# Expert weight fills issued from two queues: the second expert's by ScalarE, the first one's by SyncE

### What is the reference?

```python
def moe_ffn(h, w_router, b_router, w_gate_up, b_gate_up, w_down, b_down):
    ...
    for e in range(N_EXPERTS):
        gu = ht @ w_gate_up[e] + b_gate_up[e]
        gate = jnp.minimum(gu[:, :D_EXPERT], SWIGLU_LIMIT)
        up = jnp.clip(gu[:, D_EXPERT:], -SWIGLU_LIMIT, SWIGLU_LIMIT)
        act = (up + 1.0) * (gate * jax.nn.sigmoid(SWIGLU_ALPHA * gate))
        y = y + combine[:, e:e + 1] * (act @ w_down[e] + b_down[e])
    return y.reshape(B, T, D)
```

### Which lines change?

SyncE's function for a fill is now shared. SyncE issues fills 0, 2, 4, ... of each job (the first expert's), and ScalarE issues fills 1, 3, 5, ... (the second expert's) on its own queue, between its activations. Fills 9 and 11 of a job are at the head of ScalarE's part of that job, fill 1 of the next job follows, and fills 3, 5 and 7 of the next job come after the sigmoids, after the copies for the down matmuls, and after the copies of the result. The fills of the first job up to fill 8 stay with SyncE. ScalarE's jobs are unrolled and looped so that the index of the expert is known in each. The slots, the waits of each fill on its slot and all the computation are the same.

```diff
+        def fill(eng, i, p, m, pair, fresh=False):
+            a, kind, q = job_fills[m]
+            s = slot_of(p, m)
+            if not fresh:
+                eng.wait_ge(spent[s], fills_before(i, p, m))
...
+            eng.dma_start(slot(s).rearrange("p (k n) -> p k n", k=nk), src).then_inc(landed[s], 16)
...
             def job(i, p, pair, last=False):
-                for m in range(JOB_FILLS - 2 if last else JOB_FILLS):
-                    expert_fill(i, p, m, pair)
+                for m in range(0, JOB_FILLS - 2 if last else JOB_FILLS, 2):
+                    fill(sp, i, p, m, pair)
                 if last:
                     for half in range(2):
-                        for m in range(JOB_FILLS - 2, JOB_FILLS):
-                            half_fill(i, p, m, pair, half)
+                        half_fill(sp, i, p, JOB_FILLS - 2, pair, half)
...
-            for m in range(RING, JOB_FILLS):
-                expert_fill(0, 0, m, 0)
+            expert_fill(0, 0, 10, 0)
...
-            def job(i, p):
+            def job(i, p, pair, following, last=False):
                 j = CYCLE * i + p
+                nxt = (i, p + 1) if p < CYCLE - 1 else (i + 1, 0)
+                def fetch(m):
+                    if following is not None:
+                        fill(act, *nxt, m, following)
+                fill(act, i, p, 9, pair)
+                if last:
+                    half_fill(act, i, p, 11, pair, 0)
+                    half_fill(act, i, p, 11, pair, 1)
+                else:
+                    fill(act, i, p, 11, pair)
+                fetch(1)
                 for a in range(2):
                     act.wait_ge(j_g, 2 * j + a + 1)
                     act.activation(sS[:, a, :], gS[:, a, :], ACT.Sigmoid, scale=ALPHA).then_inc(j_sg, 1)
+                fetch(3)
                 for a in range(2):
                     act.wait_ge(j_T, 2 * j + a + 1)
                     act.activation(actT[:, 4 * a:4 * a + 4, :], ps[a][:, :].rearrange("p (k s) -> p k s", k=4),
                                    ACT.Copy).then_inc(j_aT, 1)
+                fetch(5)
                 for a in range(2):
                     if a == 0:
                         act.wait_ge(j_D, j + 1)
                     else:
                         act.wait_ge(*down_end(i, p))
                     act.activation(yS[:, a, :], ps[4 + a][:, :], ACT.Copy).then_inc(j_y, 1)
+                fetch(7)
```

More of the change, by code:

```diff
@@ L429, in down_end, with half_fill @@
             return spent[slot_of(p, 11)], fills_before(i, p, 11) + 1
+        def fill(eng, i, p, m, pair, fresh=False):
[3 more added lines that the diff above has]
+                eng.wait_ge(spent[s], fills_before(i, p, m))
+            e = 2 * pair + a
+            view, nk = (gu_v, 2) if kind == "gu" else (dn_v, 4)
+            if isinstance(e, int):
+                src = view[e, q, :, :, :]
+            else:
+                src = view[bass.ds(e, 1), q, :, :, :].rearrange("e p k n -> p (e k) n")
+            eng.dma_start(slot(s).rearrange("p (k n) -> p k n", k=nk), src).then_inc(landed[s], 16)
+        def half_fill(eng, i, p, m, pair, half):
+            a, kind, q = job_fills[m]
+            s = slot_of(p, m)
+            if half == 0:
+                eng.wait_ge(spent[s], fills_before(i, p, m))
+            eng.dma_start(slot(s).rearrange("p (k n) -> p k n", k=4)[:, 2 * half:2 * half + 2, :],
+                          dn_v[2 * pair + a, q, :, 2 * half:2 * half + 2, :]).then_inc(landed[s] if half else s_half, 16)
         @block.sync
@@ L439, in expert_fill @@
             def expert_fill(i, p, m, pair, fresh=False):
[L441 to L460, removed]
+                fill(sp, i, p, m, pair, fresh)
             def job(i, p, pair, last=False):
-                for m in range(JOB_FILLS - 2 if last else JOB_FILLS):
-                    expert_fill(i, p, m, pair)
+                for m in range(0, JOB_FILLS - 2 if last else JOB_FILLS, 2):
+                    fill(sp, i, p, m, pair)
                 if last:
                     for half in range(2):
-                        for m in range(JOB_FILLS - 2, JOB_FILLS):
-                            half_fill(i, p, m, pair, half)
+                        half_fill(sp, i, p, JOB_FILLS - 2, pair, half)
             rows_out = out[0].rearrange("(t p) d -> p t d", p=P)
@@ L873, in job @@
                     act.activation(yS[:, a, :], ps[4 + a][:, :], ACT.Copy).then_inc(j_y, 1)
[L875 to L883, removed]
+                fetch(7)
+            job(0, 0, 0, 1)
+            with act.Fori(0, PAIRS // CYCLE - 1) as i:
+                for p in range(1, CYCLE):
+                    job(i, p, CYCLE * i + p, CYCLE * i + p + 1)
+                job(i + 1, 0, CYCLE * i + CYCLE, CYCLE * i + CYCLE + 1)
             for p in range(1, CYCLE):
-                job(PAIRS // CYCLE - 1, p)
+                job(PAIRS // CYCLE - 1, p, PAIRS - CYCLE - 1 + p, PAIRS - CYCLE + p)
+            job(PAIRS // CYCLE, 0, PAIRS - 1, None, last=True)
             act.wait_ge(s_flag, 1)
@@ L888, in _ @@
             with act.If(more > 0):
[L889 to L895, removed]
+                for m in (1, 3, 5, 7):
+                    fill(act, PAIRS // CYCLE, 1, m, 0)
+                for r in range(1, ROUNDS):
+                    with act.Fori(0, PAIRS // CYCLE) as i:
+                        for c in range(CYCLE):
+                            cycles, p = divmod(PAIRS * r + c, CYCLE)
+                            job(i + cycles, p, CYCLE * i + c, CYCLE * i + c + 1)
+                    cycles, p = divmod(PAIRS * r + PAIRS - 1, CYCLE)
+                    done = r == ROUNDS - 1
+                    job(cycles, p, PAIRS - 1, None if done else 0, last=done)
         @block.vector
```

### What did one profiled run look like?

How to read it: one execution, slowest core, us unless ns; L and a number is a source line. 1 busy time by engine, 2 the same in 40 slices (tenths; PEclk the granted TensorE clock), 3 DMA queues, 4 the chain that set the end, 5 groups by cost and what they waited for, 6 DMA issues and landing times.

```text
span 1306.6 us, 14092 instructions
## 1 busy us (share of the span) xinstructions
PE 1229.7 (94%) x5788; PEld 598.7 (46%) x5788; DVE 346.7 (27%) x673; ACT 157.8 (12%) x295; POOL 35.9 (3%) x65
## 2 busy tenths in 40 slices
PE   8999989999989999999989889999989889999988
PEld 7687887458543443333424233343424333333423
DVE  2747762221133121131202113031202113031202
ACT  3353221012220010000001000000001000000001
POOL 4100220000000000000000000000000000000000
PEclk9999999999979999999999999999999999999999
DMA  8634410280939999999999999999999999999996
GB/s 255 221 129 128 131 65 1 65 313 21 385 130 409 427 428 427 427 429 427 429 428 428 429 427 429 429 427 429 428 429 428 428 429 429 428 427 427 428 425 257
DMA packets 56325, 445.39 MB, mean 341 GB/s; under 512 B 12408, under 2 KB 12440, under 8 KB 31320
## 3 DMA queue, kind: packets, MB, share of 16 engines
q1 hardware_dynamic: 53240, 444.69, 82.4%
q10 hardware_dynamic: 3040, 0.08, 0.1%
HBM read 443.69 MB, written 1.07 MB: 340 GB/s over the span
## 4 chain that ended last, share of the span: by engine, by line
PE 65%; DMA 32%; DVE 2%; issue 1%; ACT 1%; SPq 0%; DVEq 0%; ACTq 0%
DMA ring<-in_w_down_dram 21%; PE ps L1954 17%; PE ps L1907 13%; DMA early<-in_w_down_dram 10%; PE ps L1382 9%; PE ps L1852 4%; PE ps L1389 4%; PE ps L1615 2%; PE ps L1666 2%; PE ps L1806 2%; PE ps L1470 1%; DMA ring<-in_w_in_dram 1%; PE ps L1859 1%; PE ps L1923 1%; PE ps L1580 1%
## 5 line engine op out<-in xcount | busy, mean ns | idle before, releaser
L1907 PE MATMUL ps<-ring,work 128*64 128x512 f32 x1376 | 348.9, 605 | 27.8 <-DMA ring<-in_w_gate_up_dram 17.1
L1907 PEld LDWEIGHTS ps<-ring,work 128*64 128x64 f32 x1376 | 111.6, 139 | 232.8 <-issue 222.6
L1954 PE MATMUL ps<-ring,work 128*64 128x512 f32 x688 | 194.4, 596 | 6.4 <-DMA early<-in_w_down_dram 3.2
L1300 DVE TENSOR_TENSOR xs<-xs,ps 128x512 f32<-128x512 f32 x64 | 44.0, 688 | 403.0 <-PE ps L1859 403.0
L1907 PE MATMUL ps<-early,work 128*64 128x512 f32 x256 | 118.0, 616 | 4.6 <-DMA kvx<-in_w_gate_up_dram 4.5
L1907 PE MATMUL ps<-kvx,work 128*64 128x512 f32 x256 | 113.2, 595 | 0.0
L1954 PEld LDWEIGHTS ps<-ring,work 128*64 128x64 f32 x688 | 57.5, 137 | 94.9 <-issue 79.0
L863 ACT ACTIVATE work<-work 128x512 f32<-128x512 f32 x32 | 20.2, 630 | 576.5 <-DVE work L1312 576.5
L1382 PE MATMUL ps<-rowsT,ring 128*128 128x256 f32 x384 | 84.4, 380 | 3.7 <-DMA ring<-in_w_in_dram 2.1
L1954 PE MATMUL ps<-rowsT,work 128*64 128x512 f32 x176 | 79.1, 597 | 3.5 <-DMA ring<-in_w_down_dram 3.5
L1907 PE MATMUL ps<-rowsT,work 128*64 128x512 f32 x160 | 72.4, 606 | 10.5 <-DMA ring<-in_w_gate_up_dram 10.5
(11 more groups left out here) (303 smaller groups left out, 1133.5 us busy)
## 6 DMA issues: line engine op xcount, KB each, us to landing
ring<-in_w_gate_up_dram SPq DMA_DIRECT2D x86, 2048.0 KB, 31.1
ring<-in_w_down_dram SPq DMA_DIRECT2D x41, 2048.0 KB, 31.8
early<-in_w_gate_up_dram SPq DMA_DIRECT2D x16, 2048.0 KB, 33.2
kvx<-in_w_gate_up_dram SPq DMA_DIRECT2D x16, 2048.0 KB, 30.0
rowsT<-in_w_down_dram SPq DMA_DIRECT2D x11, 2048.0 KB, 31.8
rowsT<-in_w_gate_up_dram SPq DMA_DIRECT2D x10, 2048.0 KB, 31.6
ring<-in_w_in_dram SPq DMA_DIRECT2D x7, 2048.0 KB, 11.0
early<-in_w_down_dram SPq DMA_DIRECT2D x5, 2048.0 KB, 31.8
```

The source lines that it names most:

```text
L1300: V.tensor_tensor(dst, dst, ps[banks[tb]][:, :], ALU.add).then_inc(j_add, 1)
L1907: ins = M.matmul(ps[b][r, :], hgT[:, k, r], w[a][:, kk, WIDE * b:WIDE * b + WIDE], start=False, stop=(k == KD - 1))
L1954: ins = M.matmul(ps[4 + b][r, :], actT[:, k, r], w[a][:, kk, WIDE * b:WIDE * b + WIDE], start=False, stop=(k == KF - 1))
```

### What were the times without the change?

| | |
|---|---|
| time, median of 3 | 1309.07 us (1308.97 to 1309.57) |
| profiled execution: its own time | 1308.35 us |
| profiled execution: its span | 1306.6 us |
| TensorE busy | 1229.7 us (94%) |
| ScalarE busy | 157.8 us (12%) |
| DMA moved | 445.39 MB, mean 341 GB/s |
| of it the one queue of weights, q1 | 444.69 MB, 82.4% of 16 engines' span |

### What did the forecast say?

The prediction took the weight stream on the DMA engines as the bound: 892 us at an unchanged rate, so a change of 0, plus up to 1 us at the tail. Predicted 1309.5 us, range 1304 to 1319 us.

### Did it help?

Change in run time: +0.36%.

| | before | after |
|---|---|---|
| time, median | 1308.95 us (1307.77 to 1309.93, 8 runs) | 1313.67 us (1312.51 to 1314.36, 8 runs) |
| profiled execution: its own time | 1308.35 us | 1314.36 us |
| profiled execution: its span | 1306.6 us | 1312.6 us |

The ratio is 1.0036, with a 95% interval of 1.0025 to 1.0047. The medians differ by 4.7 us. The two profiled executions differ by 6.0 us: the one before lies 0.6 us under its median, the one after is the longest of its eight, 0.7 us above. What the traces show is to be read with that margin.

What follows compares the result with a forecast made beforehand.

Steps and rivals of the forecast that it cites:

- the kernel is bound by the weight stream: From 420 us on: DMA engines always busy at 426 to 427 GB/s; one job takes 58.9 us, its twelve fills' time.
- The sum: Whole weight stream: it runs from 391.79 us to 1284.1 us, which is 892 us; with the rate unchanged the change is 0.
- the rate stays: Stream over two queues: both feed the same engines and no byte is added or removed; at unchanged rate, change 0.
- The feared loss of 1%: Stream rate: engines alternating between two queues might lose 1%, adding 9 us to 892 us, ending at about 1318 us.
- ScalarE's issues and copies cost nothing: On ScalarE: issues of 0.33 us, some fills 1 to 2 us later, small against a 31.8 us backlog; copies 0.33 us later.
- an odd fill that lands some microseconds off does no harm, as long as the engines are fed: Within a pair: the odd fill may land some microseconds after the even one, holding a slot longer but leaving engines fed.
- The skew within a pair: Fills of a pair over two queues: the odd one may now land after the even one by some microseconds.
- the 5.4 us in which TensorE idles per job: TensorE's idle time in each job: 5.4 us, claimed to absorb a copy that comes 0.33 us later.
- the last halves over two queues add up to 1 us: At the tail: the last halves come over two queues, not in one order, which may add up to 1 us.
- The prediction's point: Whole kernel: predicted 1309.5 us, with chance 0.48 of a time within 0.2% of the kernel before.

### Why the prediction missed the 4.7 us

**The main cause.** The two queues share the DMA engines evenly (from 600 to 1200 us 128.47 and 128.50 MB), and this undid the order in which the weights arrive. The weights of a job of two experts come as twelve fills of 2,048 KB. TensorE needs them in pairs, one fill of each expert (6 and 7, the last of gate-and-up, then 8 and 9, the first of down), but in a ring of nine slots a job's fill 7 gets its slot together with fill 8. On one queue fill 7 landed at 1274.3 us and fill 8 at 1279.2 us in the last job; on two queues, issued within 0.01 us of each other, they landed at 1280.9 and 1281.1 us. TensorE waited for 7 and got 8 with it. It fell 5.6 us behind in the first job that is held by data, stayed 4.4 to 5.6 us behind, and started the last down matmuls 5.85 us late. That fill 7 was also issued 4.5 us later than before, since TensorE was late already, is not why it landed late: with all fills of the last job issued by SyncE it was issued at 1248.17 us and landed at 1273.8 us. With all fills issued by ScalarE on one queue, in the old order, the kernel took 1309.1 us; with the two queues kept in all jobs but the last two, 1309.4 us; the changed kernel took 1313.7 us and the one before 1308.4 to 1309.0 us. No run had two queues, whole fills and the old order together; that a second queue by itself costs nothing rests on the unchanged 428 GB/s and on the fourteen jobs that kept it.

The Trainium skill's page "DMA: Bandwidth & Descriptors" says in its section "Queues, rings and completion order" that each DMA engine takes turns, packet by packet, between the queues that have work. The landings agree: 32.7 and 32.9 us for two fills issued at once on two queues, 30.6 and 35.1 us for two issued in turn on one. So does a stretch in which the packets of the two queues had different lengths: with fill 7 of the last job moved to SyncE, from 1278 to 1287 us SyncE's queue moved 203 packets and ScalarE's 204, but 2.29 and 1.51 MB. There the turns were equal in packets and not in bytes.

**That the kernel is bound by the weight stream: right.** After the change a job takes 641.66 - 582.92 = 58.7 us, as before, and TensorE is busy for 547 of 590 us. The sum took 1284.1 us as the end of the stream; that is the landing of fill 9 of the last job, and the last halves come until 1293 us or so. Since the rate didn't change, nothing hangs on it.

**That the rate stays: right.** 428 GB/s in the stage, before and after. The feared loss of 1%, which would have given 1318 us, did not come. The same page, in "Issuing engines are not separate DMA queues", says that transfers started by different engines run on the same DMA engines and interleave, and that only time at the issuing engine is saved; the unchanged rate agrees.

**That ScalarE's issues and copies cost nothing: right within what was measured.** An issue takes 0.35 us there. ScalarE alone as the issuer gave a ratio of 1.0002 (0.9993 to 1.0011).

**That an odd fill that lands some microseconds off does no harm, as long as the engines are fed: the step that failed.** This put the order at nothing. The prediction looked at the DMA engines (never idle) and at the length of the stream, and both held: the last bytes came between 1292 and 1296 us in both kernels. It took from this that the end stays. But the end is set by TensorE, which can only start on what it needs next. The skew within a pair was foreseen: in the last job fill 7 landed 4.9 us after fill 6 before the change (1274.3 and 1269.4 us) and 9.6 us after it now (1280.9 and 1271.3 us). What was missed is that TensorE waits for the later of the two. Nor could the 5.4 us in which TensorE idles per job absorb this, as they are themselves a wait for data in the order of the fills.

**That the last halves over two queues add up to 1 us: right in size, but the loss was elsewhere.** From the start of the last down matmuls to the end of the span it is 22.4 us before and 22.5 us after. The lag is older: TensorE has it from the job that starts its down matmuls at 582.92 us instead of 577.29.

**The size.** The missing term measured 5.6 us where it arose, 5.85 us at the last down matmuls in the traces, and 4.7 us in the medians. One fill time is 2,048 KB / 428 GB/s = 4.9 us, and this is what the mechanism gives. The rest, up to 1 us in the traces, was not taken apart; fill 8 of the last job, which the order should not have delayed, also landed 1.9 us later than before. The prediction's point, 1309.5 us, was the time without this term. That 1313.67 us lies in its range, up to 1319 us, is luck: the range was open above for another reason, a loss of rate, which did not come.

**What my own first account missed.** I held that the order costs time only at the end of the stream. With the last job's order restored (all its fills issued by SyncE) the kernel still took 1312.0 us: its fill 7 landed at 1273.8 us, but TensorE came 4.4 us late out of the job before. It makes up such a lag only in a job where data comes in the right order ahead of it, at the 5 us in which it would have idled; with the last two jobs restored it did, as the last but one took 53.7 us instead of 58.9.

### What carries over to other kernels?

Here a second queue added no bandwidth to a stream that already filled the DMA engines (428 GB/s with one and with two), and it took away what the single queue gave for nothing: that what is needed first lands first. Before splitting a stream, list which fills get their slots at the same moment and which of them the compute needs next. The loss to expect is the time of the fills that now share the engines with it, here one of 4.9 us, and in this kernel it was paid once and not in each job. If two queues are wanted for another reason, the stream can go back to one before the end, early enough for the compute engine to catch up in its idle time (here two jobs of 59 us).

### What did the runs show that I had not expected?

- A transfer on a shorter second queue overtook an older one by far: with fill 7 of the last job moved to SyncE, fill 9 on ScalarE's queue took 16.6 us to land and fill 8, issued 13 us earlier on the longer queue, 38.4 us.
- Cutting each 2,048 KB fill in two into the two halves of what each partition holds, one half on each queue, brought the stage from 428 to 422 GB/s and the page's packets from 56,327 to 82,968; the kernel took 1322.6 us. Whether the shorter packets or the two queues in one fill cost this is open.
- Cutting it in two by partitions, 64 on each queue, brought the stage to 277 GB/s at a DMA share of 1.01, and the kernel to 1821 us. Why is open: there are about as many packets as in the changed kernel (59,288 and 56,327), and the engines are busy, so each packet takes longer.
- ScalarE can issue the weight stream of the experts, twelve fills a job between six activations, at no measurable cost (1309.1 us; ratio 1.0002, 0.9993 to 1.0011).
